# Row scales and the odd mask made earlier, the odd layer's second key copy behind both high parts, x's last transfer in two

**Profiler page.** How to read it: one execution, slowest core, us unless ns; L and a number is a source line. 1 busy time by engine, 2 the same in 40 slices (tenths; PEclk the granted TensorE clock), 3 DMA queues, 4 the chain that set the end, 5 groups by cost and what they waited for, 6 DMA issues and landing times.

```text
span 279.7 us, 4262 instructions
## 1 busy us (share of the span) xinstructions
PE 263.0 (94%) x1604; PEld 234.4 (84%) x1604; DVE 180.2 (64%) x332; ACT 162.9 (58%) x306; POOL 16.3 (6%) x40
## 2 busy tenths in 40 slices
PE   8899996599999999999999999989999899999990
PEld 8689994588888888887888999989999788888880
DVE  2844979794888487657768608384952948542643
ACT  5785791877484465447456736568676776650132
POOL 3033001000110000001100000000000001000021
PEclk9999999689999999999999999999999999999997
DMA  7999754453408444444445960827043333100004
GB/s 243 399 388 386 281 222 150 151 158 145 150 4 275 173 143 153 137 167 151 153 151 191 345 216 5 292 49 259 5 152 146 86 102 124 70 0 0 0 0 150
DMA packets 22290, 44.56 MB, mean 159 GB/s; under 512 B 1024, under 2 KB 1280, under 8 KB 22272
## 3 DMA queue, kind: packets, MB, share of 16 engines
q1 hardware_dynamic: 21552, 42.73, 45.1%
q10 hardware_dynamic: 576, 1.06, 1.0%
q0 software_dynamic: 144, 0.52, 0.5%
HBM read 43.26 MB, written 1.05 MB: 158 GB/s over the span
## 4 chain that ended last, share of the span: by engine, by line
PE 72%; DVE 9%; DMA 8%; ACT 5%; issue 3%; ACTq 0%; POOLq 0%; POOL 0%; DVEq 0%
PE products L975 15%; PE products L977 15%; PE products L976 15%; DMA w_raw<-in_ab_w_in 6%; DVE w_lo L727 5%; PE products L954 5%; PE products L950 5%; PE products L952 5%; PE turned L898 4%; DMA y<-in_x_turned 2%; PE scores L994 2%; PE scores L995 2%; PE attended L1018 2%; PE attended L1019 2%; PE attended L1017 2%
## 5 line engine op out<-in xcount | busy, mean ns | idle before, releaser
L727 DVE TENSOR_TENSOR w_lo<-w_raw,w_hi 128x1024 fp32r<-128x1024 f32 x75 | 90.2, 1223 | 12.6 <-ACT w_hi L587 11.8
L587 ACT CAST w_hi<-w_raw 128x1024 fp32r<-128x1024 f32 x75 | 77.2, 1047 | 32.9 <-PE products L977 15.6
L975 PE MATMUL products<-w_hi,hnT_hi 128*128 128x512 f32 x142 | 57.6, 406 | 1.2 <-DVE w_lo L727 1.2
L976 PE MATMUL products<-w_hi,hnT_lo 128*128 128x512 f32 x142 | 56.2, 396 | 0.0
L977 PE MATMUL products<-w_lo,hnT_hi 128*128 128x512 f32 x142 | 56.1, 395 | 0.0
L950 PE MATMUL products<-hnT_hi,w_hi 128*128 128x256 f32 x192 | 54.7, 285 | 0.0
L954 PE MATMUL products<-hnT_hi,w_lo 128*128 128x256 f32 x192 | 54.3, 283 | 0.0
L952 PE MATMUL products<-hnT_lo,w_hi 128*128 128x256 f32 x192 | 54.3, 283 | 0.0
L952 PEld LDWEIGHTS products<-hnT_lo,w_hi 128*128 128x128 f32 x192 | 36.8, 192 | 0.1
L950 PEld LDWEIGHTS products<-hnT_hi,w_hi 128*128 128x128 f32 x192 | 36.8, 191 | 0.1
L954 PEld LDWEIGHTS products<-hnT_hi,w_lo 128*128 128x128 f32 x192 | 36.8, 191 | 0.0
(11 more groups left out here) (146 smaller groups left out, 334.9 us busy)
## 6 DMA issues: line engine op xcount, KB each, us to landing
w_raw<-in_c_w_in SPq DMA_DIRECT2D x16, 1024.0 KB, 5.5
w_raw<-in_ab_w_in SPq DMA_DIRECT2D x12, 1024.0 KB, 6.4
w_raw<-in_ab_w_out SPq DMA_DIRECT2D x4, 1024.0 KB, 5.2
w_raw<-in_c_w_out SPq DMA_DIRECT2D x4, 1024.0 KB, 5.1
w_raw<-in_ab_w_in SPq DMA_DIRECT2D x3, 512.0 KB, 7.9
h<-in_x SPq DMA_DIRECT2D x2, 512.0 KB, 12.0
out<-hn SPq DMA_DIRECT2D x4, 256.0 KB, 2.2
w_raw<-in_ab_w_in SPq DMA_DIRECT2D x2, 256.0 KB, 3.6
```

The costliest lines, as they stand in the source:

```text
L587: nc.scalar.copy(w_hi[:, n % SPLIT_SLOTS, :, :], w_raw[:, half % RAW_SLOTS, part, :]).then_inc(hi_ready, 1)
L727: nc.vector.tensor_tensor(w_lo[:, n % SPLIT_SLOTS, :, :], w_raw[:, half % RAW_SLOTS, part, :], w_hi[:, n % SPLIT_SLOTS, :, :].bitcast(fp32 ...
L975: nc.tensor.matmul(to[:], xh, w_hi[:, slot, half_item, :], start=begins, stop=False)
L976: nc.tensor.matmul(to[:], xl, w_hi[:, slot, half_item, :], start=False, stop=False)
```

**Timings so far.**

- median of 3 runs: 280.58 us (280.35 to 281.52)
- profiled execution: 281.7 us, span 279.7 us
- PE busy: 263.0 us (94%)
- DVE busy: 180.2 us (64%)
- ACT busy: 162.9 us (58%)
- HBM: 158 GB/s over the span

**Computes.**

```python
def even_layer(hn, w_in, w_out, ln_g, ln_b, w_s, b_s):
    u, v, g_a, q, k, vv, g_b = split(hn @ w_in)            # 7 x 512 columns
    y_a = chunked_gmlp(u, v, ln_g, ln_b, w_s, b_s) * silu(g_a)
    y_b = causal_attention(q, k, vv) * silu(g_b)           # 8 heads of 64
    return concatenate([y_a, y_b]) @ w_out

def odd_layer(hn, w_in, w_out):
    q, k, v, g = split(hn @ w_in)                          # 4 x 1024 columns
    y = dilated_mixture(q, k, v)                           # 16 heads of 64; windows (128,1), (512,4), (2048,16)
    return (y * silu(g)) @ w_out

def reference(x, norm_g, final_norm_g, ...):
    h = x
    for layer in range(2):
        hn = rms_norm(h, norm_g[layer])
        h = h + (even_layer, odd_layer)[layer](hn, ...)
    return rms_norm(h, final_norm_g)
```

**Modification.** The step `rows` (TensorE turns 1/rms into rows) moves from 5 to 3 half items behind the start of the group of queries, and `windows` from 10 behind to 1 ahead of it. ScalarE's copy of the rows becomes a step of its own, right behind the evacuation of the value group. In set 0 of heads, the first two scores move from half item 3 to 4 and the first transpose from 6 to 7. In odd sets ScalarE makes its second copy of k after the high parts of both banks instead of between them. The last transfer of turned x, chunks 4 to 7, becomes two: 4 and 5 stay on ScalarE's queue, 6 and 7 go to SyncE's, behind the first half of the weights.

```diff
 HEADS_AT = (
     ((10, 14, 19, 23),
-     (6, 9, 10, 12, 14, 17, 19, 21),
-     (3, 3, 6, 9, 10, 12, 13, 17)),
+     (7, 9, 10, 12, 14, 17, 19, 21),
+     (4, 4, 6, 9, 10, 12, 13, 17)),
...
-ROWS_AT, WINDOWS_AT = (5, 10)
+ROWS_AT, WINDOWS_AT = (3, -1)
...
             out.append(("evacuate", g))
+            if GROUPS_OF_BANKS[g][0] == "value":
+                out.append(("rows_copy", 0))
...
-        xT_loaded = [sem(f"xT_loaded{i}") for i in range(4)]
+        xT_loaded = [sem(f"xT_loaded{i}") for i in range(5)]
...
                     sp.dma_start(w_raw[:, 0, 2:4], rows[:, 2:4]).then_inc(w_loaded[0], 16)
+                    sp.dma_start(xT[:, 6:8], rest_of_x[:, 6:8]).then_inc(xT_loaded[4], 16)
...
-            nc.scalar.dma_start(xT[:, 4:8], rest_of_x[:, 4:8]).then_inc(xT_loaded[3], 16)
+            nc.scalar.dma_start(xT[:, 4:6], rest_of_x[:, 4:6]).then_inc(xT_loaded[3], 16)
...
-                    act.wait_ge(xT_loaded[(0, 1, 2, 2, 3, 3, 3, 3)[n]], 16)
+                    act.wait_ge(xT_loaded[(0, 1, 2, 2, 3, 3, 4, 4)[n]], 16)
...
-                elif what == "rows":
+                elif what == "rows_copy":
                     act.wait_ge(rows_turned, 1)
...
-                            if kind == "key" and KEYS_AGAIN_BY[i] == "act":
+                            if kind == "key" and KEYS_AGAIN_BY[i] == "act" and set_of_heads(n) == 0:
                                 keys_again(act, nc.scalar.copy, n, i)
...
+                elif what == "again" and KEYS_AGAIN_BY[step[2]] == "act" and set_of_heads(n):
+                    keys_again(act, nc.scalar.copy, n, step[2])
```

**Effect.** The edit saved 1.7% of the run time.

The changed kernel takes 276.33 us (median of 4 runs, 275.33 to 276.48) against 280.74 us of the kernel before in the same comparison: ratio 0.9832, 95% interval 0.980 to 0.9864. It is faster, by 4.4 us; the forecast was 275.2 us with a range of 273.3 to 277.8. Single executions over 1.5% above the fastest of the same kernel count as slow, and no median, range or ratio here includes them.

The account below looks back on a forecast made before the run. TensorE was taken to bound the kernel once past VectorE's chain to the first scores. Gains of 3.5, 1.4 and 2.3 us, less 1.4 and 0.3, made about 5.5 us: 275.2 us, range 273.3 to 277.8.

Parts of the forecast that it names:

- Mask out of the chain, 3.5 us: VectorE's chain to the first scores: odd mask moves into idle time, k_low starts near 47.1 us instead of 50.55.
- Delay of the first weights by the mask, 0.3 us: First quarters' w_lo: the mask overruns VectorE's 2.91 us gap by about 0.6 us, mostly absorbed by the weight queue; costs 0.3.
- First scores half an item later, worth 1.4 us: Set 0, head 0: 1.4 us of TensorE products fill the wait for k_low, leaving some 0.8 of 5.6 us.
- New wait of 1.4 us before the scores of head 2: TensorE, set 0: the mask of head 0, near 53.8 instead of 57.3, stops these scores for about 1.4 us.
- Products back at full clock, 2.3 us: TensorE's two stretches behind the k_low wait, at 0.50 and 0.53 clock, run at full instead, gaining 2.3 us.
- sixth term: Odd sets' second copies of k: said to lie off TensorE's path, with no wait in the list, and given nothing.

**Why the forecast held, and which of its steps failed.**

The main cause of the gain is the odd layer's mask. VectorE made it (3.5 us) in the chain that ends in k_low, for which TensorE's first scores waited 5.6 us. Moved alone, with nothing else of the change, to where VectorE is idle, it took the kernel from 281.62 to 276.79 us (ratio 0.9842); the whole change has 0.9832. The forecast named this cause, and 275.2 us were forecast, 276.33 measured. Of the five terms of its sum, by the traces:

- **Mask out of the chain, 3.5 us:** held. k_low starts 3.9 us earlier (46.69 against 50.55 us).
- **Delay of the first weights by the mask, 0.3 us:** not seen. The w_lo behind the mask starts 0.7 us late, the next one is on time, and the queue absorbed it. The queries do start 0.5 us later than before, but TensorE's last wait ahead of them ends at 11.01 us, before the mask is made (17.61 us). That start differs from run to run (18.8 to 19.3 us), with x's transfer whole or split.
- **First scores half an item later, worth 1.4 us:** failed. The step was that the half item only fills a wait. It does fill it: the wait for k_low vanishes. But a place in the list is a place in every engine's order. One more w_lo (1.2 us) now comes ahead of the first masks on VectorE, and the scores of head 2 wait 2.6 us. With the first scores and the first transpose alone put back, the waits of these heads are 1.5 and 1.1 us, the same sum, and the kernel takes 274.71 us (ratio 0.9752 against 0.9832). With the later scores kept and the masks ahead of that w_lo, the wait is 1.5 us and the time 274.96 us (0.9768).
- **New wait of 1.4 us before the scores of head 2:** mis-sized, it is 2.6 us, for the same reason: the two w_lo ahead of the masks became three. (The 57.3 us that the forecast gave as the mask of head 0 is the start of head 1's; head 0's starts at 56.72 and ends at 57.35 us, so the place was right as its end.)
- **Products back at full clock, 2.3 us:** only part came. Before, 5.7 us ran at 0.50 and 0.53, by an estimate from these rows 2.7 us longer than at full. After, 3.3 us at 0.52 are left behind the single wait of 2.6 us, some 1.6 us too long, so that about 1.1 us came back. With x's last transfer left whole the same wait was followed by 1.00, and that profiled execution was 1.5 us shorter. The Trainium skill says, under "TensorE: Matmul & The Clock Gate", section "Part 1: The HAM clock gate", that in the kernels measured for it the gate took two ratios only, half and full, and that the point where it turns to full differs from run to run. The rows agree with the two values, 0.50 and 1.00. That the clock falls behind a wait of 2.6 us in one kernel and not in another is read from these traces, and what decides it stays open.

A sixth term was missing: the forecast gave the odd sets' copies of k nothing, on the ground that no wait in the list bears on them. One did: the turns of the odd sets (TensorE's transposes of the probabilities, `probs`) waited 2.3 us for probs. With both high parts of k made first, VectorE no longer waits 0.98 us between its two pairs of k_low, so w_lo, masks and probs come about 1 us earlier in each odd set, and the waits fall to 0.4 us. With ScalarE's copy alone put back between the high parts they are 2.3 us again, and the kernel takes 279.2 us (ratio 0.9907).

So the total came out near the forecast partly by luck, because misses cancel: the first set of heads, to which the forecast of 5.5 us went, gave 3.9 us in the traces, and the copies, forecast at nothing, gave 1.9, while the start took 0.5. And the terms are not additive. The mask alone takes 4.4 us from the kernel before by its ratio, but putting it back costs the changed kernel only about 2 us (1.6 by the ratios, 0.989 against 0.9832, whose intervals overlap, and 2.1 in the profiled spans). The later first scores hide part of the chain, the slow products behind a long wait hide the next wait, and the changed kernel still has its 3.3 us at half clock, where the kernel with the mask alone moved stays at full.

The move of `rows` was not tried alone. The scaling of the queries by these rows starts at 34.11 us against 34.21 before, right behind a w_lo in both traces, so neither shows a wait for them. The change with all of its parts but the mask keeps a wait of 3.7 us for k_low.

**What to carry to other kernels.**

Work for a later stage that sits in the chain of the engine that others wait for should go to where that engine is idle, and the list of its idle times before each instruction tells where. When one list orders all engines, ask of each shifted step what comes ahead of it on every engine, not on the waiting one alone: a wait that was filled on TensorE came back as a w_lo ahead of the masks on VectorE. And search the list of waits for the end of the chain that a change shortens (here the turns' wait for probs), not for the names of the instructions that it moves.

**What the runs showed of the hardware.**

One wait and two shorter ones of the same sum had different prices. A wait of 2.6 us was followed by 3.3 us at a granted clock of 0.52 in the changed kernel, by 0.57 over the same stretch with the odd copies put back, and by 1.00 with x's transfer whole. Waits of 1.5 and 1.1 us, 5 us apart, left it at 1.00. A short wait was no safeguard: with the odd copies put back, a wait of 1.2 us before a turn was followed by 0.50 from 220 to 222 us, while the same wait with the mask alone moved left the clock at full:

```profile
219.00:222.00 3.00, 3.00 (x16) 2.48 (x15) 1.62 (x7) 2.02 (x10) 0.00 (x0) 1.00 0.28 100
```
